# All eight heads of a triangular inverse per step, over four quadrants of TensorE

### Which function is being tuned?

```python
def step(s, inp):
    r_t, w_t, k_t, v_t, kk_t, a_t = inp
    sa = jnp.einsum('bhvk,bhk->bhv', s, -kk_t)
    s = s * w_t[:, :, None, :] + sa[..., None] * (kk_t * a_t)[:, :, None, :] + v_t[..., None] * k_t[:, :, None, :]
    return s, jnp.einsum('bhvk,bhk->bhv', s, r_t)
```

### Which lines change?

The X and the XT of a level are now one step each for all eight heads. Heads 0 to 3 use row halves as before; the starting blocks of heads 4 to 7 are copied to the other row half ("seed"), so that their matmuls join the one row half with the other column half, and all four quadrants of TensorE take turns. The level masks hold a unit block diagonal, and the strict upper triangle gets a unit diagonal; XT then gives the new inverse itself instead of what is to be subtracted. VectorE transposes it straight from PSUM, and ScalarE copies it to SBUF, heads 4 to 7 in two pieces with the halves exchanged. GpSimd makes the new masks once at the start. ORDER and the weights in PRODUCTS are changed.

```diff
+        ch.after(tt(e.blocks[:, 0], e.eye2, e.pair_st, ALU.subtract))
+        ch.wait()
+        ch.after(tt(e.pair_st, e.pair_st, e.eye2, ALU.add))
+        for n in range(5):
+            ch.after(tt(e.blocks[:, (n + 1) % 2], e.blocks[:, n % 2], e.lv[:, n, :], ALU.add))
+            ch.wait()
+            ch.after(tt(e.lv[:, n, :], e.blocks[:, n % 2], e.lv[:, n, :], ALU.subtract))
+            ch.wait()
...
 ORDER = [
-    ("shift",), ("w", 0), ("ba",), ("ka",), ("br",), ("clump",), ("turn", 0), ("tw", 0), ("turn", 1),
-    ("s", 0), ("mu", 0), ("X", 0, 0), ("mu", 1), ("X", 0, 1), ("XT", 0, 0), ("XT", 0, 1), ("o",),
-    ("turn", 2), ("X", 1, 0), ("X", 1, 1), ("mu", 2), ("tanh",), ("key",), ("y",), ("sq",), ("XT", 1, 0), ("lora",),
-    ("w", 1), ("XT", 1, 1), ("X", 2, 0), ("X", 2, 1), ("scan",), ("XT", 2, 0), ("XT", 2, 1), ("tw", 1),
-    ("mix",), ("X", 3, 0), ("ssq",), ("X", 3, 1), ("norm",), ("XT", 3, 0), ("XT", 3, 1), ("rn",), ("s", 1),
-    ("X", 4, 0), ("X", 4, 1), ("feat",), ("XT", 4, 0), ("XT", 4, 1), ("y_out",),
+    ("shift",), ("w", 0), ("ba",), ("tw", 0), ("ka",), ("br",), ("clump",), ("turn", 0), ("s", 0), ("mu", 0),
+    ("X", 0), ("mu", 1), ("turn", 1), ("XT", 0), ("o",), ("turn", 2), ("mu", 2), ("tanh",), ("key",), ("y",),
+    ("X", 1), ("lora",), ("XT", 1), ("sq",), ("w", 1), ("X", 2), ("scan",), ("XT", 2), ("tw", 1), ("mix",),
+    ("ssq",), ("X", 3), ("norm",), ("XT", 3), ("rn",), ("X", 4), ("feat",), ("XT", 4), ("s", 1), ("y_out",),
 ]
...
-PRODUCTS = {"ba": 18, "ka": 16, "br": 16, "w": 12, "tw": 16, "s": 16, "y": 16, "X": 8, "XT": 8, "turn": 4, "lora": 4, "o": 36, "ssq": 2, "rn": 4}
+PRODUCTS = {"ba": 18, "ka": 16, "br": 16, "w": 12, "tw": 16, "s": 16, "y": 16, "X": 10, "XT": 10, "turn": 4, "lora": 4, "o": 36, "ssq": 2, "rn": 4}
...
-                def take_x(j, n, q):
-                    act.wait_ge(ev["x_mm"], level_at(j, n, q))
-                    rows = rows_in(j)
-                    copy(xm[rows, 4 * q:4 * q + 4], q4(AA[q])[rows]).then_inc(ev["x_sb"], 1)
+                def seed(j):
+                    act.wait_ge(ev["t_init"], 2 * (j + 1))
+                    for c in Tile(j).halves:
+                        one = copy(tts[j % 2][rows_of(1 - c), 4:8], tmp[rows_of(c), 4:8])
+                    one.then_inc(ev["t_seed"], 1)
+
+                def take_x(j, n):
+                    act.wait_ge(ev["x_mm"], level_at(j, n))
+                    if j < TILES:
+                        copy(xm.rearrange("p (q h) k -> p q h k", q=2), q8(AA2)).then_inc(ev["x_sb"], 1)
...
+                def take_t(j, n):
+                    act.wait_ge(ev["xt_mm"], level_at(j, n))
+                    dst, rows = tts[j % 2], rows_in(j)
+                    if n == levels_of(j) - 1:
+                        copy(dst[rows].rearrange("p (q h) k -> p q h k", q=2), q8(AA2[rows], 1)).then_inc(ev["ttn"], 1)
+                        return
+                    copy(dst[rows, 0:4], q4(AA[0], 1)[rows]).then_inc(ev["t_even"], 1)
+                    act.wait_ge(ev["tmn"], 2 * level_at(j, n + 1) - 1)
+                    for c in Tile(j).halves:
+                        one = copy(dst[rows_of(1 - c), 4:8], q4(AA[1], 1)[rows_of(c)])
+                    one.then_inc(ev["ttn"], 1)
...
-                    ch.after(tt(both(tmp), q8(PP2), mask2(e.pair_st), ALU.mult))
+                        dve.wait_ge(ev["t_seed"], j)
                     tt(both(ab), q8(PP2), mask2(e.up_strict), ALU.mult).then_inc(ev["ab"], 1)
-                    ch.wait()
-                    tt(tts[j % 2], tmp, e.eye2.rearrange("p (o t) -> p o t", o=1).to_broadcast((P, H, C)), ALU.add).then_inc(ev["t_init"], 1)
+                    dve.wait_ge(ev["ab"], j + 1)
+                    tt(ab, ab, each(e.eye2, H), ALU.add).then_inc(ev["ab_unit"], 1)
+                    dve.wait_ge(ev["ab_unit"], j + 1)
+                    tt(tts[j % 2][:, 0:4], ab[:, 0:4], each(e.pair_st, 4), ALU.mult).then_inc(ev["t_init"], 1)
+                    tt(tmp[:, 4:8], ab[:, 4:8], each(e.pair_st, 4), ALU.mult).then_inc(ev["t_init"], 1)
...
-                def merge(j, n, q):
-                    rows, hs = rows_in(j), slice(4 * q, 4 * q + 4)
-                    dve.wait_ge(ev["xt_mm"], level_at(j, n, q))
-                    tt(tts[j % 2][rows, hs], tts[j % 2][rows, hs], q4(AA[q], 1)[rows], ALU.subtract).then_inc(ev["ttn"], 1)
-                    if n < levels_of(j) - 1:
-                        dve.wait_ge(ev["ttn"], level_at(j, n, q))
-                        flip(j, q)
+                def flip(j, n):
+                    if n == levels_of(j) - 1:
+                        return
+                    rows = rows_in(j)
+                    dve.wait_ge(ev["xt_mm"], level_at(j, n))
+                    dve.transpose(tm[rows, 4:8], q4(AA[1], 1)[rows]).then_inc(ev["tmn"], 1)
+                    dve.wait_ge(ev["t_even"], (LEVELS - 1) * j + n + 1)
+                    dve.transpose(tm[rows, 0:4], q4(AA[0], 1)[rows]).then_inc(ev["tmn"], 1)
...
-                    for h in range(4 * q, 4 * q + 4):
-                        for c in Tile(j).halves:
-                            mm = quad(AA[q], c, c, (h % 4) * C, abm[n], tm, h, **one)
+                    both_ways = ((0, 0, 0), (1, 1, 0), (1, 0, 1), (0, 1, 1)) if j < TILES else ((0, 0, 0), (1, 0, 1))
+                    for h in range(4):
+                        for q, c, oc in both_ways:
+                            mm = quad(AA[q], c, oc, h * C, abm[n], tm, 4 * q + h, **one)
                     mm.then_inc(ev["x_mm"], 1)
...
-                    for h in range(4 * q, 4 * q + 4):
-                        for c in Tile(j).halves:
-                            mm = quad(AA[q], c, c, (4 + h % 4) * C, xm, tts[j % 2], h, **one)
+                    both_ways = ((0, 0, 0), (1, 1, 0), (1, 0, 1), (0, 1, 1)) if j < TILES else ((0, 0, 0), (1, 1, 0))
+                    for h in range(4):
+                        for q, rc, c in both_ways:
+                            mm = quad(AA[q], rc, c, (4 + h) * C, xm, tts[j % 2], 4 * q + h, **one)
                     mm.then_inc(ev["xt_mm"], 1)
```

More of the change, by code:

```diff
@@ L172, in gpsimd @@
         ch.wait()
+        tt = pool.tensor_tensor
+        ch.after(tt(e.blocks[:, 0], e.eye2, e.pair_st, ALU.subtract))
[6 more added lines that the diff above has]
+            ch.wait()
         ch.after(pool.memset(e.keep.rearrange("p (q r) -> p q r", r=C)[:, :, 0:1], 0.0))
@@ L1190, in state_at, with level_at @@
     return 2 * i + c
-def level_at(j, n, q):
-    return (j * LEVELS + n) * 2 + (q + 1)
+def level_at(j, n):
+    return j * LEVELS + n + 1
 def last_level(j):
-    return level_at(j, levels_of(j) - 1, 1)
+    return level_at(j, levels_of(j) - 1)
 def phase_mix(nc, io, e):
@@ L1257, in phase_mix @@
             "raw_loaded", "diff", "pm", "diff_r", "pm_r", "sg_zero", "tanh", "lora_mm", "gates", "kk0", "sq", "ssq_mm", "root", "rn", "rn_sb", "rn_mm", "cs", "decay",
-            "mix", "kf", "feat_d", "feat_p", "bonus", "prod_mm", "last_mm", "ab", "t_init", "abm0", "abm", "ak", "rk", "rb", "turned", "turned_sb",
+            "mix", "kf", "feat_d", "feat_p", "bonus", "prod_mm", "last_mm", "ab", "ab_unit", "t_init", "t_seed", "t_even", "abm0", "abm", "ak", "rk", "rb", "turned", "turned_sb",
             "x_mm", "x_sb", "xt_mm", "tmn", "ttn", "y_mm", "y_sb", "z0_mm", "w_sb", "tw_mm", "nz_sb",
@@ L1480, in levels @@
                 def levels(j):
-                    pool.wait_ge(ev["ab"], j + 1)
+                    pool.wait_ge(ev["ab_unit"], j + 1)
                     if j:
@@ L1636, in spread @@
                     copy(krows, krn[:, :].rearrange("p (h o) -> p h o", o=1).to_broadcast((P, H, HD))).then_inc(ev["rn_sb"], 1)
-                def take_x(j, n, q):
-                    act.wait_ge(ev["x_mm"], level_at(j, n, q))
-                    rows = rows_in(j)
-                    copy(xm[rows, 4 * q:4 * q + 4], q4(AA[q])[rows]).then_inc(ev["x_sb"], 1)
+                def seed(j):
[7 more added lines that the diff above has]
+                        copy(xm.rearrange("p (q h) k -> p q h k", q=2), q8(AA2)).then_inc(ev["x_sb"], 1)
+                    else:
+                        copy(xm[rows_of(0), 0:4], q4(AA[0])[rows_of(0)])
+                        copy(xm[rows_of(1), 4:8], q4(AA[1])[rows_of(1)]).then_inc(ev["x_sb"], 1)
+                def take_t(j, n):
[9 more added lines that the diff above has]
+                    one.then_inc(ev["ttn"], 1)
                 def take_turn(j, q):
@@ L1711, in _ @@
                     elif name == "X":
+                        if args[1] == 0:
+                            seed(args[0])
                         take_x(*args)
+                    elif name == "XT":
+                        take_t(*args)
                     elif name == "turn":
@@ L1834, in mask2, with each @@
                     return m.rearrange("p (o q t) -> p o q t", o=1, q=1).to_broadcast((P, 2, 4, C))
-                def flip(j, q):
-                    rows, hs = rows_in(j), slice(4 * q, 4 * q + 4)
```

(46 more changed lines are left out.)

### Where does the old version spend its time?

The page is one execution under the profiler, slowest core; times in us unless marked ns, Lnnn a source line. Parts: engine busy times, 40 slices in busy tenths (PEclk is TensorE's granted clock), DMA queues, the critical chain, the costliest instruction groups (busy, mean ns, idle before and its releaser), DMA issues.

```text
span 664.8 us, 18392 instructions; the slowest of 8 cores (649.0 to 664.8 us)
## 1 busy us (share of the span) xinstructions
PE 596.9 (90%) x7730; PEld 547.8 (82%) x7730; DVE 406.9 (61%) x894; ACT 257.8 (39%) x557; POOL 292.5 (44%) x409
## 2 busy tenths in 40 slices
PE   4999998998999998689999888999999989798894
PEld 3889997998899998578888778888888878687794
DVE  4848897467695400475858575767668755822533
ACT  5914131121312111737372627455454627232203
POOL 6713599999890001477333352453445753200000
PEclk9999999698987999789999989999999979969698
DMA  8734322144522269842630405050504030121543
GB/s 250 170 82 140 115 65 75 17 98 85 102 53 37 55 148 276 215 172 41 185 108 23 144 2 165 2 165 2 163 4 130 3 129 3 47 84 37 186 130 111
DMA packets 60676, 66.81 MB, mean 101 GB/s; under 512 B 30937, under 2 KB 45145, under 8 KB 60594
## 3 DMA queue, kind: packets, MB, share of 16 engines
q1 hardware_dynamic: 55922, 65.33, 34.6%
q10 hardware_dynamic: 4672, 0.31, 0.5%
HBM read 56.09 MB, written 8.13 MB: 97 GB/s over the span
## 4 chain that ended last, share of the span: by engine, by line
PE 35%; ACT 11%; DVE 9%; issue 4%; POOL 2%; DMA 1%; DVEq 0%; ACTq 0%; POOLq 0%
PE banks L2055 11%; PE banks L2049 8%; PE banks L2145 3%; PE banks L2045 3%; PE banks L2275 2%; ACT L1621 2%; PE banks L2231 2%; PE banks L2215 1%; PE banks L2063 1%; PE banks L2121 1%; ACT neg_z L1555 1%; ACT L1629 1%; DMA raw<-projected 1%; PE banks L2137 1%; POOL ab_levels L1485 1%
## 5 line engine op out<-in xcount | busy, mean ns | idle before, releaser
L356 PE MATMUL proj_ps<-h_hi,w_high 128*128 128x384 f32 (+1 forms) x312 | 108.1, 347 | 1.5 <-PEq L198 0.8
L358 PE MATMUL proj_ps<-h_hi,w_low 128*128 128x384 f32 (+1 forms) x312 | 104.3, 334 | 0.0
L357 PE MATMUL proj_ps<-h_lo,w_high 128*128 128x384 f32 (+1 forms) x312 | 104.2, 334 | 0.0
L1485 POOL TENSOR_TENSOR ab_levels<-ab_t,level_masks 128x512 f32<-128x512 f32 x33 | 48.1, 1485 | 55.2 <-DVE ab_t L1848 55.2
L2049 PE MATMUL banks<-h_ext,own_w_even 128*128 128x136 f32 (+1 forms) x448 | 69.3, 300 | 1.9 <-PEq L2345 1.9
L2049 PEld LDWEIGHTS banks<-h_ext,own_w_even 128*128 128x128 f32 x448 | 59.2, 198 | 6.4 <-issue 3.2
L356 PEld LDWEIGHTS proj_ps<-h_hi,w_high 128*128 128x128 f32 x312 | 62.3, 200 | 2.3 <-ACT proj_out L226 1.1
L357 PEld LDWEIGHTS proj_ps<-h_lo,w_high 128*128 128x128 f32 x312 | 62.5, 200 | 0.0
L358 PEld LDWEIGHTS proj_ps<-h_hi,w_low 128*128 128x128 f32 x312 | 62.3, 200 | 0.0
L2055 PE MATMUL banks<-t_t,x_m 64*64 64x64 f32 x1312 | 54.4, 224 | 5.6 <-ACT x_m L1555 5.4
L1878 DVE TENSOR_TENSOR t_t<-t_t,banks 128x256 f32<-128x256 f32 (+1 forms) x84 | 33.6, 406 | 41.1 <-PE banks L2055 40.3
(11 more groups left out here) (354 smaller groups left out, 1308.8 us busy)
## 6 DMA issues: line engine op xcount, KB each, us to landing
own_w_even<-in_w_in SPq DMA_DIRECT2D x6, 2048.0 KB, 10.4
w_raw<-in_w_in SPq DMA_DIRECT2D x13, 512.0 KB, 4.8
own_w_odd<-in_w_up SPq DMA_DIRECT2D x3, 2048.0 KB, 10.4
projected<-proj_out SPq DMA_DIRECT2D x9, 516.5 KB, 5.8
raw<-projected SPq DMA_DIRECT2D x8, 580.5 KB, 7.1
xt<-in_x_window SPq DMA_DIRECT2D x8, 512.0 KB, 6.7
own_w_even<-in_w_in SPq DMA_DIRECT2D x8, 512.0 KB, 5.9
own_w_odd<-in_w_in SPq DMA_DIRECT2D x2, 2048.0 KB, 10.5
```

Source lines behind the costliest of these rows:

```text
L356: pe.matmul(out, whi, xhi, start=first, stop=False)
L357: pe.matmul(out, whi, xlo, start=False, stop=False)
L358: return pe.matmul(out, wlo, xhi, start=False, stop=last)
L1485: tt(abm[n], ab, e.lv[:, n:n + 1, :].to_broadcast((P, H, C)), ALU.mult).then_inc(ev["abm"], 1)
```

### What were the times without the change?

| what | value |
|---|---|
| measured, median of 3 runs | 668.78 us (668.32 to 695.1) |
| the profiled execution: its time, its span | 666.54 us, 664.8 us |
| TensorE busy, share of the span | 596.9 us, 90% |
| VectorE, GpSimd, ScalarE busy | 406.9, 292.5, 257.8 us |
| TensorE busy in 285 to 565 us | 261.5 of 280 us |
| ScalarE busy in 285 to 565 us | 144.2 of 280 us |
| VectorE busy in 285 to 565 us | 190.4 of 280 us |
| granted TensorE clock, core 2 (slowest) | 0.943 |

### Faster or slower?

Change in run time: +3.4%.

| | before | after |
|---|---|---|
| median, device us | 668.32 (5 runs, 663.1 to 695.1) | 691.09 (5 runs, 685.46 to 713.73) |
| ratio, 95% interval | | 1.0336, [1.0274, 1.0399] |
| span of the profiled execution | 664.8 us | 683.8 us |
| TensorE busy, whole span | 596.9 us | 574.5 us |
| ScalarE busy, whole span | 257.8 us | 299.8 us |

A forecast was written before the change was run, and what follows sets the result against it. TensorE was taken to bound the kernel from about 290 to 597 us. Its 5.5 us saving per slot, mostly given back to ScalarE's longer stretch, left about 1 us, 8 us over eight slots: 660 us, range 638 to 684.

The forecast's parts named there:

- TensorE's saving: In the inverse's two products: four quadrants would cut 109 us to 61, some 5.5 us per full slot.
- ScalarE's load and place: Copies of each level's new inverse, 1.2 us per level, would lie on the path, lengthening ScalarE's stretch by 3 to 5 us.
- the sum: Per slot, 5.5 us less TensorE work, mostly given back to stalls: about 1 us net gain, 8 us over eight slots.
- The counter-case in the forecast: ScalarE stretch 5.5 us longer, rest of slot 3.3 us shorter, 686 us in all; chance of over 2% slower 0.24.
- the lost overlap between the halves: X and XT round trips no longer overlap the other four heads; with three copies, 3 to 5 us on ScalarE's stretch.
- the subtraction mattered little: VectorE would lose its subtractions in the inverse, 33.6 us, said to have mattered little.

### Why was the prediction wrong?

The forecast was 660 us, within 638 to 684; the kernel took 691.09 us, 3.4% more than before (interval 2.7 to 4.0%).

**Main cause.** The change hands the new inverse of every level to ScalarE: three copies, 0.39 us and twice 0.38 us, and each stands in ScalarE's order behind table loads, gate activations and exponentials. The stretch of a slot that ScalarE paces, from the LoRA products to the key norms, grew from 12.5 to 16.7 us. With these copies moved to VectorE it was 12.4 us, and the time 672.0 against 669.6 us. With such copies added to the old kernel, and read by nobody, the old kernel took 713.5 us. TensorE waits for what ScalarE delays, and its granted clock falls with these waits. The longer stretch alone was nearly balanced by TensorE's saving; by the rows below, most of the 3.4% came with the lower clock.

**Right: TensorE's saving.** The inverse on four quadrants was put at 61 us instead of 109, and took 67.4 us. The Trainium skill states, in "TensorE: Matmul & The Clock Gate", Part 3 on packing small matmuls, that matmuls in different tiles of the array run concurrently. The trace agrees, with 26 ns per record against 42 ns on two quadrants.

**Right: ScalarE's load and place.** Expected were 1.2 us of copies per level and 3 to 5 us more in the stretch; measured were 1.15 us and 4.2 us (3.0 us where the granted clock was 1.00). The timeline of ScalarE in the changed kernel (start us, us, engine, line, operation, how many) shows the order:

```profile
408.94 1.28 ACT L1615 ACT_TABLE_LOAD   x1
410.24 1.15 ACT L1615 ACTIVATE sg<-banks,vec 128x128 f32<-128x128 f32 x4
411.25 1.16 ACT L1615 ACTIVATE a<-banks,vec 128x128 f32<-128x128 f32 x4
412.25 1.23 ACT L1562 ACTIVATE t_t<-banks 128x256 f32<-128x256 f32 x3
413.38 0.62 ACT L1621 ACTIVATE sq<-kk_b 128x512 f32<-128x512 f32 x1
414.38 0.60 ACT L1562 ACTIVATE x_m<-banks 128x512 f32<-128x512 f32 x1 [0.38 <-PE banks L2089]
```

and TensorE's timeline beside it, with its idle time in brackets:

```profile
408.98 0.69 PE L2089 MATMUL banks<-t_t,x_m 64*64 64x64 f32 x32 [0.83 <-ACT x_m L1562]
409.60 0.96 PE L2083 MATMUL banks<-h_ext,own_w_even 128*128 128x136 f32 x6
410.49 0.68 PE L2175 MATMUL banks<-state,alpha 64*64 64x64 f32 x16
413.62 0.69 PE L2089 MATMUL banks<-t_m,ab_levels 64*64 64x64 f32 x32 [2.45 <-ACT t_t L1562]
415.03 1.13 PE L2089 MATMUL banks<-t_t,x_m 64*64 64x64 f32 x32 [0.71 <-ACT x_m L1562]
416.09 1.73 PE L2083 MATMUL banks<-h_ext,own_w_even 128*128 128x136 f32 x6
```

The XT of level 1 is done at 409.67. Its copies start at 412.25, as the last gate ends. TensorE waits 2.45 us for them. The Trainium skill, "TensorE: Matmul & The Clock Gate", in its section on architectural detail (the array as sixteen 32x32 sub-arrays), says that ScalarE's queue is strictly first in, first out. The trace agrees: the copy waited 2.6 us behind the table load and the gates.

**Wrong: the sum.** The forecast set the stretch's 3 to 5 us against TensorE's whole saving of 5.5 us in a slot, and came out 1 us ahead, 8 us over eight slots. But TensorE's saving inside the stretch shortens nothing there, because ScalarE paces it. Only the saving in the rest of the slot counts. Where the granted clock was 1.00 (12 of 64 stretches and 11 of 56 rests on the eight cores), the stretch was 3.0 us longer and the rest 3.2 us shorter than the same ones before. Over eight stretches and seven rests that is some 2 us lost in place of 8 us gained, so this step accounts for about 10 of the 31 us between forecast and measurement (an estimate from these rows). The counter-case in the forecast (5.5 us longer, 3.3 us shorter, 686 us) had the saving in the rest right. That its total came close to the 691 us is luck: it put the stretch 2.5 us too long, and this stood in for a fall of the clock that it did not have either.

**Missing: TensorE's clock.** The forecast had no term for it, and this is the larger miss. Between 284 and 600 us the granted clock fell from 0.96 to 0.99 on the eight cores to 0.85 to 0.87; the levels are 2.4 and 1.2 GHz. The rows above show it: after idle times of 2.45 and 0.71 us the same 32 records took 1.13 us instead of 0.69, and six projection matmuls 1.73 us instead of 0.96. This also ate the saving in the rest: over all slots of core 0, at every clock, the stretch was 4.2 us longer and the rest only 1.1 us shorter. In the mean of the eight cores the slots took 24.7 us longer than before, against the 2 us that the rows at a clock of 1.00 add up to. So an estimate of the clock's part is some 20 us; no run held the clock up throughout to show it. With 17 unread matmuls per slot put into the waits, the clock was 0.95, the rest of a slot 21.2 instead of 22.2 us, and the time 685.8 us, or 1.0195 of the old kernel's time in place of 1.0336. So some 9 us of 22 came back with the clock. Its part can be larger, since the unread matmuls cost time themselves: the stretch stayed at 16.6 us with them, while stretches of the changed kernel at a clock of 1.00 took 15.0 us. More of them did not help: with 24 and 28 per slot the ratios were 1.0238 and 1.0328, and their intervals overlap that of the changed kernel. The fall of the clock is itself a result of the waits for ScalarE: with the copies on VectorE it was 0.95 again, and with matmuls in the waits too.

**The half steps.** The forecast also blamed the lost overlap between the halves. With the steps merged and reordered, but on two quadrants and with VectorE's subtraction, the old kernel took 659.9 us, 1.6% less, with a stretch 0.5 us longer (13.0 us) and a rest 1.6 us shorter. Merging is not what lost the time.

**Left open.** With the copies on VectorE the slots sum to 6.6 us less than before on core 0 (257.0 against 263.6 us), and yet the measured time is the same. In the mean of the eight profiled cores the slots are 4.5 us shorter, but they begin 5.5 us later, and what follows the last of them takes 3.5 us longer. Why is not shown; the beginning differs by 11 us between the cores of the old kernel alone. That the subtraction mattered little was not tried alone.

### What carries over to other kernels?

Work taken from the busiest engine counts only in the stretches that this engine paces; cut the loop into stretches by the engine that ends the waits, and add up savings and costs within each. A copy that moves to another engine costs by its place in that engine's order, not only by its length: it waits behind what stands ahead of it (2.6 us behind a table load and eight activations here), and it delays all that stands behind it even if nobody reads it. Where a change makes TensorE wait, add a term for its clock: here the direct cost and the saving nearly cancelled, and the clock decided.

### What was not expected of the hardware?

- Waits of at most 2.7 us each, 54.4 us in all between 284 and 600 us of the slowest core, went with a granted clock of 0.87 there; on the slowest core before it was 0.96. The three that make up most of it:

```profile
PE banks L2089 <- ACT t_t L1562: 15.4, 12, 2.6
PE banks L2269 <- ACT key_rnorm_rows L1562: 15.4, 8, 2.5
PE banks L2089 <- ACT x_m L1562: 14.7, 17, 2.7
```

- Unread matmuls brought the clock back from 0.87 to 0.95. One 128x128x128 matmul in fp32 took two records of 0.12 to 0.13 us (32 records in 3.73 us, 16 in 2.05 us) at the full clock.
- The change cost 3.4% with 41.8 us less of matmul time in the inverse, while the copies added alone cost 6.3%.
